# Experts of a 256-token encoder layer taken by token count, in steps of 96+32, 64+64 and four times 32 slots

## The chip, the cores and the metric
The kernel is one program on one core of a Trainium2 chip. The metric is the device time of an execution in microseconds. The program is written by hand: each engine has its own instruction stream, and the streams meet at semaphores only.

## What is computed
One encoder layer on x of 256 tokens by 1024 channels, all in float32:

```
h  = LN(x)
h1 = LN(alpha*h + Mixer(h))          # retention, neighbourhood attention, HGRN2, differential attention
scores = sigmoid(h1 @ w_router)      # 64 experts in 8 groups
# per token: the 4 best groups, in them the 8 best experts; their scores, normalised, times 2.5
routed = sum over a token's 8 experts e of
         c[token, e] * (silu(h1 @ w_e_gate[e]) * (h1 @ w_e_up[e])) @ w_e_down[e]   # 1024 -> 256 -> 1024
shared = (silu(h1 @ w_s_gate) * (h1 @ w_s_up)) @ w_s_down
out = LN(alpha*h1 + routed + shared)
```

An expert's three matrices are 3.15 MB, all 64 experts 201 MB. 256 tokens with 8 experts each make 2048 places, 32 for an expert on the mean.

## The kernel before
The mixer fills the first 345 us and isn't touched. Then comes the mixture of experts.

**Router.** TensorE computes the scores (line 750) and the shared expert's gate and up products, one per tile of 128 tokens (`dense_gate_up`, line 724). VectorE picks groups and experts (lines 1548 to 1592) and leaves the mask `chosen` and the weights `comb`. Five products of the mask with a triangle and with ones (lines 760 to 764) number each expert's tokens: `place` holds for each token and expert its slot (line 1616). `compare_group` (line 1621) compares places with slot numbers and gives `sel`, the 0/1 matrix from tokens to slots, for a group of two steps. The shared expert's down product (`dense_down`, line 740) runs beside it; then `gather` and step 0.

**Steps.** A step handles two experts with 64 slots each (`CAP`), one in output partitions 0 to 63 and one in 64 to 127. Its parts on TensorE, in order: `gate_up` (line 795), in two halves of four k each, in which tiles of 64 columns of the two experts take turns; half of the gather for the next group (line 776); the scatter of the step before (line 804); turning `sel` (line 845), slot weights (line 788), turning the hidden values (line 851); the other half of the gather; and the down product (line 867), in four groups of one product per expert. ScalarE computes the silu and copies high parts (lines 1129, 1137, 1143, 1147), VectorE the hidden values and low parts (lines 1634, 1692, 1702, 1705). There are 33 steps: 32 pairs of experts in their order, and a last one, the lanes.

**Lanes.** Up to two experts with more than 64 tokens get 64 more slots in step 32. VectorE finds them (lines 1642 on), and GpSimd fetches their weights a second time with indirect DMAs (`lane_rows`, line 1224), two experts whatever the counts are. If tokens are left even so, all engines run a fallback over 64 dense experts (`if_over`).

**Weights.** A ring holds two pairs (`gu`, `dn`). SyncE issues five DMAs for a pair (lines 363 and 367): gate and up for the first four k, the same for the last four, and down. Each waits until TensorE has used the part that it overwrites, two steps back (`gu_used`, `dn_used`). SyncE's queue is in order, so what is issued behind a wait waits too. Pairs 0 and 1 are loaded once the mixer's last product (`pe_used`) has freed the ring, after the shared expert's weights.

Of the kernel before, what the change touches and what calls it, by code (L numbers as in the profile page):

```python
# [38 lines left out]
PAIRS = N_EXPERTS // 2  # L39
LANES = 2  # L40
STEPS = PAIRS + 1
CAP = 64
COLS = N_EXPERTS + 4
# [6 lines left out]

def constants():
# [34 lines left out]
    own = (np.arange(4)[None, :] % 2 == p // CAP).astype(np.float64)  # L88
    slot = np.concatenate([np.tile(e, (P, 1)), np.tile(N_EXPERTS - 1 - e, (P, 1)), own, 2 * p, 2 * p + 1, p, 0 * p], 1)
# [41 lines left out]
def build(nc, A, out):  # L131
# [83 lines left out]
    slot_no = m.at(r_in + 10 * KB + 512, "slot_no", [P, 136])  # L215
    up_ones = m.at(r_in + 11 * KB + 512, "up_ones", [P, 2, P])
    tk = m.at(r_in + 12 * KB + 512, "tk", [P, 1024])
    comb = m.at(r_in + 16 * KB + 512, "comb", [P, NT, COLS])
    place = m.at(r_in + 17 * KB + 256, "place", [P, NT, COLS])
    comb_over = m.at(r_in + 18 * KB, "comb_over", [P, NT, 64])  # L220
    over = m.at(r_in + 18 * KB + 512, "over", [P, 8], mybir.dt.int32)
    lane_gu = m.at(r_in + 18 * KB + 544, "lane_gu", [P, LANES, 2], mybir.dt.int32)
    lane_dn = m.at(r_in + 18 * KB + 576, "lane_dn", [P, LANES, 1], mybir.dt.int32)
    lane_sel = m.at(r_in + 18 * KB + 640, "lane_sel", [P, LANES, 64])
    wc = m.at(r_in + 19 * KB + 256, "wc", [P, NT, STEPS, 4], F32R)
    hid = m.at(r_in + 21 * KB, "hid", [P, NT, HID])
    ident_r = m.at(r_in + 23 * KB, "ident_r", [P, P], F32R)
    sil = m.at(r_in + 32 * KB, "sil", [P, NT, HID])
# [33 lines left out]
    h1T_act h1T_dve logits scores_ready comb_ready mask_ready ranks ranks_read h1s_hi h1s_lo wc_hi wc_lo over_ready ident_ready  # L262
    ws_gu_landed ws_dn_landed sh_gate_up sh_silu sh_hid sh_turned sh_hidT sh_down
    gu0_landed0 gu0_landed1 gu1_landed0 gu1_landed1 dn_landed0 dn_landed1 lanes_ready lane_gu0 lane_gu1 lane_dn
# [63 lines left out]
    def _(sp):  # L328
# [23 lines left out]
        def expert(w, e):  # L352

            return w[0, bass.ds(e, 1)].rearrange("a r c -> (a r) c")

        def pair_of(w, q):

            return w[0, 2 * q:2 * q + 2] if isinstance(q, int) else w[0, bass.ds(q * 2, 2)]

        def load_gate_up(q, s, h):  # L360
            for j, name in enumerate(("w_e_gate", "w_e_up")):
                src = pair_of(A[name], q).rearrange("e (p h k) c -> p e h (k c)", h=2, k=4)[:, :, h]
                sp.dma_start(gu[s][h][:, :, j].rearrange("p e k c -> p e (k c)"), src).then_inc(gu_landed[s][h], 16)

        def load_down(q, s):
            src = pair_of(A["w_e_down"], q).rearrange("e (p j) c -> p e (j c)", j=2)
            sp.dma_start(dn[s][:].rearrange("p e j c -> p e (j c)"), src).then_inc(dn_landed[s], 16)

        def load_pair(q, s):
# [15 lines left out]
        for q in range(2):  # L385
            for h in range(2):
                load_gate_up(q, q, h)
            load_down(q, q)
        with sp.Fori(1, PAIRS // 2) as i:
            for s in range(2):  # L390
                load_pair(i * 2 + s, s)
# [4 lines left out]
        with if_over(sp):  # L396
            with sp.Fori(0, N_EXPERTS) as e:
                sp.wait_ge(S["fb_down"], e + 1)
                for j, name in enumerate(("w_e_gate", "w_e_up")):
                    sp.dma_start(fb_gu[:, j].rearrange("p k c -> p (k c)"),  # L400
                                 expert(A[name], e).rearrange("(p k) c -> p (k c)", k=KD)).then_inc(S["fb_landed"], 16)
                sp.dma_start(fb_dn[:].rearrange("p j c -> p (j c)"),
                             expert(A["w_e_down"], e).rearrange("(p j) c -> p (j c)", j=2)).then_inc(S["fb_landed"], 16)
# [9 lines left out]
    def _(pe):  # L413
# [339 lines left out]
        for t in range(NT):  # L753
            dense_gate_up(t, ws_gu).then_inc(S["sh_gate_up"], 1)
# [9 lines left out]
        mm(ps[:, 0, 128:192], ones, msk1, start=False, stop=True).then_inc(S["ranks"], 1)  # L764
# [18 lines left out]
        def sum_weights(q, r):  # L783

            for t in range(NT):
                w = wc[:, t].rearrange("p q c -> p (q c)")
                w = w[:, 4 * q:4 * q + 4] if isinstance(q, int) else w[:, bass.ds(q * 4, 4)]
                last = mm(ps[:, Y_BANK, 256:260], own_sel(r, t), w, start=t == 0, stop=t == NT - 1)  # L788
            return last

        def gate_up(r, h):

            for k in range(4):
                for e in range(2):
                    last = mm(ps[CAP * e:CAP * (e + 1), G_BANK, :].rearrange("p (j c) -> p j c", j=2),  # L795
                              xg[r // 2][:, 4 * h + k, (r % 2) * P + CAP * e:(r % 2) * P + CAP * (e + 1)],
                              gu[r % 2][h][:, e, :, k, :], start=h == 0 and k == 0, stop=h == 1 and k == 3)
            last.then_inc(gu_used[h], 1)

# [8 lines left out]
        def step(q, r, fills, first=False, last=False):  # L808

            s = r % 2  # L810
# [5 lines left out]
            if last:  # L816
                pe.wait_ge(S["lane_gu0"], 16 * 2 * LANES)
            else:
                pe.wait_ge(gu_landed[s][0], fills * 32)
            gate_up(r, 0)  # L820
            if first:
                pe.wait_ge(S["wc_lo"], 1)
                sum_weights(0, 0).then_inc(S["weights_summed"], 1)
            if last:
                pe.wait_ge(S["lane_gu1"], 16 * 2 * LANES)
            else:
                pe.wait_ge(gu_landed[s][1], fills * 32)
            gate_up(r, 1)

            nxt = 1 - r // 2  # L830
            if not last:
                if r % 2 == 0:
                    pe.wait_ge(S["sel_ready"], fills + 1)
# [12 lines left out]
            if not last:  # L846
                turned = sum_weights(q + 1, (r + 1) % 4)
# [5 lines left out]
            if not last:  # L853
# [3 lines left out]
            if last:  # L857
                pe.wait_ge(S["lane_dn"], 16 * LANES)
            else:
                pe.wait_ge(dn_landed[s], fills * 16)  # L860
                pe.wait_ge(S["cw_parts"], q + 2)
# [896 lines left out]
```

## Time and profile before

| | us |
|---|---|
| median of 3 runs | 908.58 (907.64 to 909.28) |
| the profiled execution, its own time | 907.69 |
| its span | 905.9 |
| TensorE busy | 854.1 (94%), 5064 products |
| VectorE, ScalarE busy | 365.1 (40%), 258.0 (28%) |
| HBM read | 266.65 MB |

The profile's page gives busy times and a chain of work that ended last; in it TensorE has 87% of the span. Line 795 alone, the experts' gate and up products, is 25% of the chain, line 867, the down products, 13%. Times in the rows are microseconds from the start of the span, where a unit isn't given. PE is TensorE's products, PEld its weight loads, DVE VectorE, ACT ScalarE, POOL GpSimd, SPq SyncE's queue of instructions. A float32 product is recorded as two instructions with a weight load each.

### The profile page before, as it was taken

The numbers are of one execution on the slowest core, as the hardware profiler recorded it, in microseconds if no ns is written. First come the engines' busy times: TensorE is split into PE (matmuls) and PEld (weight loads), VectorE is DVE, ScalarE is ACT, GpSimd is POOL, SyncE is SP. The second block draws the span as 40 slices with busy tenths as digits, with TensorE's granted clock in tenths as the row PEclk, the third lists the DMA queues.
The fourth block names the chain that finished last, engine by engine and source line by source line (L and its number), as shares of the span: only waits on it lengthen the run. The fifth ranks groups of instructions, "written<-read, shape, count | busy, mean of one in ns | idle before, by whom it ended". The sixth has DMA issues, their size and how long they took to land.

```text
span 905.9 us, 12555 instructions
## 1 busy us (share of the span) xinstructions
PE 854.1 (94%) x5064; PEld 567.7 (63%) x5064; DVE 365.1 (40%) x589; ACT 258.0 (28%) x389; POOL 82.6 (9%) x53
## 2 busy tenths in 40 slices
PE   2999998999998996999999999999999999999993
PEld 1999986999998975554545454545454545454541
DVE  5555847646563766542212221222122212221215
ACT  2445355874552422111111111111111111111110
POOL 1010003011452530000000000000000000000300
PEclk9999998999998997899999999999999999999997
DMA  9965444442432558849999999999999999999961
GB/s 323 281 232 177 142 139 138 129 152 94 140 120 67 186 215 298 345 136 416 408 416 411 416 411 415 412 415 411 415 412 413 413 414 413 414 413 414 412 261 47
DMA packets 74595, 269.27 MB, mean 297 GB/s; under 512 B 8768, under 2 KB 9664, under 8 KB 65344
## 3 DMA queue, kind: packets, MB, share of 16 engines
q1 hardware_dynamic: 67200, 256.40, 73.3%
q10 hardware_dynamic: 5920, 6.08, 2.4%
q0 software_dynamic: 1440, 6.29, 1.7%
q8 instruction: 26, 0.43, 0.2%
q14 instruction: 9, 0.07, 0.0%
HBM read 266.65 MB, written 2.10 MB: 297 GB/s over the span
## 4 chain that ended last, share of the span: by engine, by line
PE 87%; DVE 7%; ACT 2%; POOL 1%; DMA 1%; issue 1%; SPq 0%; ACTq 0%; DVEq 0%; POOLq 0%
PE ps L795 25%; PE ps L445 13%; PE ps L867 13%; PE ps L776 8%; PE ps L804 7%; PE ps L435 4%; PE ps L692 3%; PE ps L711 2%; PE ps L724 2%; PE ps L602 2%; DMA rawL<-in_w_in 1%; PE ps L851 1%; DVE wlo L1248 1%; POOL accS L319 1%; ACT whi L925 1%
## 5 line engine op out<-in xcount | busy, mean ns | idle before, releaser
L795 PE MATMUL ps<-gu,xg 128*64 128x512 f32 x1056 | 232.5, 592 | 0.8 <-issue 0.8
L795 PEld LDWEIGHTS ps<-gu,xg 128*64 128x64 f32 x1056 | 75.9, 137 | 150.4 <-issue 150.4
L445 PE MATMUL ps<-aT,whi 128*128 128x256 f32 x800 | 152.5, 289 | 4.1 <-DVE aT L1273 4.1
L445 PEld LDWEIGHTS ps<-aT,whi 128*128 128x128 f32 x800 | 129.2, 196 | 5.7 <-DVE aT L1273 4.5
L1248 DVE TENSOR_TENSOR wlo<-rawL,whi 128x2048 fp32r<-128x2048 f32 x43 | 99.7, 2320 | 55.2 <-ACT whi L925 55.1
L867 PE MATMUL ps<-dn,hidT 128*64 128x512 f32 x528 | 120.6, 598 | 0.6 <-ACT hidT L1147 0.6
L445 PE MATMUL ps<-aT,wlo 128*128 128x256 f32 x400 | 114.7, 287 | 0.0
L1702 DVE SCALAR_TENSOR_TENSOR hid<-ps,small,sil 128x256 f32<-128x256 f32 x33 | 16.0, 485 | 194.6 <-ACT sil L1143 194.6
L925 ACT CAST whi<-rawL 128x2048 fp32r<-128x2048 f32 x43 | 81.8, 1908 | 40.1 <-DMA rawL<-in_w_in 17.4
L776 PEld LDWEIGHTS ps<-sel,h1s 128*128 128x128 f32 x544 | 69.4, 191 | 26.6 <-issue 26.4
L1692 DVE TENSOR_TENSOR ys<-ps,ys 128x512 fp32r<-128x512 f32 x66 | 45.7, 692 | 94.5 <-ACT ys L1137 94.5
L776 PE MATMUL ps<-sel,h1s 128*128 128x256 f32 x544 | 81.9, 294 | 0.0
L445 PEld LDWEIGHTS ps<-aT,wlo 128*128 128x128 f32 x400 | 78.5, 196 | 0.0
L867 PEld LDWEIGHTS ps<-dn,hidT 128*64 128x64 f32 x528 | 35.2, 136 | 61.3 <-issue 57.1
L1137 ACT CAST ys<-ps 128x512 fp32r<-128x512 f32 x66 | 38.7, 586 | 118.3 <-PE ps L867 118.3
L1143 ACT ACTIVATE sil<-ps 128x256 f32<-128x256 f32 x33 | 12.7, 386 | 203.4 <-PE ps L795 203.4
L804 PE MATMUL ps<-ys,selT 128*128 128x512 f32 x264 | 66.6, 394 | 0.3 <-DVE ys L1692 0.3
L804 PEld LDWEIGHTS ps<-ys,selT 128*128 128x128 f32 x264 | 47.4, 189 | 10.8 <-DVE ys L1692 1.5
L1224 POOL DMA_INDIRECT gu<-in_w_e_gate,lane_gu x4 | 4.0, 999 | 499.9 <-PE ps L795 499.0
L435 PE MATMUL ps<-whi,aT 128*128 128x512 f32 (+1 forms) x160 | 48.3, 379 | 0.0
L1705 DVE CAST selT<-ps 128x256 fp32r<-128x256 f32 x33 | 14.0, 426 | 74.6 <-PE ps L788 73.3
L435 PEld LDWEIGHTS ps<-whi,aT 128*128 128x128 f32 x160 | 29.8, 193 | 7.1 <-issue 2.0
(246 smaller groups left out, 864.2 us busy)
## 6 DMA issues: line engine op xcount, KB each, us to landing
gu<-in_w_e_gate SPq DMA_DIRECT2D x64, 1024.0 KB, 12.1
gu<-in_w_e_up SPq DMA_DIRECT2D x64, 1024.0 KB, 15.5
dn<-in_w_e_down SPq DMA_DIRECT2D x32, 2048.0 KB, 13.8
rawL<-in_w_in SPq DMA_DIRECT2D x36, 512.0 KB, 5.1
rawL<-in_w_gate SPq DMA_DIRECT2D x32, 512.0 KB, 4.2
rawL<-in_w_out SPq DMA_DIRECT2D x8, 512.0 KB, 4.2
rawL<-in_w_br_diff SPq DMA_DIRECT2D x4, 512.0 KB, 4.3
xin<-in_x SPq DMA_DIRECT2D x2, 512.0 KB, 6.6
```

Source lines behind the costliest of these rows:

```text
L435: last = mm(ps[:, bank, off:off + width], aT[:, a, 4 * half + k, t * P:(t + 1) * P], wv[w][:, k, c0:c0 + width], start=first, stop=half == ...
L445: last = mm(ps[:, bank, off:off + TOKENS], wv[w][:, k, c0:c0 + P], aT[:, a, 4 * half + k, :], start=first, stop=half == 1 and k == 3 and ( ...
L602: last = mm(ps[:, 4 + d, c * TOKENS + t * P:c * TOKENS + t * P + P], logf[:, t, d * 256 + c * P:d * 256 + c * P + P], seg0[:, d, t] if lv ...
L692: last = mm(ps[:, bank, (dt % 2) * TOKENS:(dt % 2 + 1) * TOKENS], wv[w][:, j, dt * P:(dt + 1) * P], yT[:, a, 2 * c + j, :], start=c != 4 a ...
L776: last = mm(ps[:, bank, k * 2 * P:(k + 1) * 2 * P], h1s[:, a, t, 2 * kk + k, :], sel[:, group, t], start=t == 0 and a == 0, stop=t == NT - ...
L795: last = mm(ps[CAP * e:CAP * (e + 1), G_BANK, :].rearrange("p (j c) -> p j c", j=2), xg[r // 2][:, 4 * h + k, (r % 2) * P + CAP * e:(r % 2 ...
L804: last = mm(ps[:, 2 * t + half, :], selT[:, parity, t], ys[:, a, half * 512:(half + 1) * 512], start=False, stop=a == 1, skip_group_check= ...
L867: down = mm(ps[CAP * e:CAP * (e + 1), Y_BANK + half, :], hidT[:, 0, j, CAP * e:CAP * (e + 1)], dn[s][:, e, j, half * 512:(half + 1) * 512] ...
L925: nc.scalar.copy(whi[:, n % 3], rawL[:, n % 3]).then_inc(S["hi_done"], 1)
L1137: nc.scalar.copy(ys[:, 0, half * 512:(half + 1) * 512], ps[:, Y_BANK + half, :]).then_inc(S["y_hi"], 1)
L1248: V.tensor_tensor(wlo[:, n % 3], rawL[:, n % 3], whi[:, n % 3].bitcast(F32), ALU.subtract).then_inc(S["lo_done"], 1)
L1692: V.tensor_tensor(ys[:, 1, half * 512:(half + 1) * 512], ps[:, Y_BANK + half, :], ys[:, 0, half * 512:(half + 1) * 512].bitcast(F32), ALU. ...
```

## The change
- **Order.** After the rank products TensorE also counts each expert's tokens with experts on partitions (output column 192). VectorE ranks the experts by count, largest first, with ties by number; experts 0 to 3 are kept in front. It builds a permutation matrix `perm`. TensorE turns the tokens' numbers and weights (four transposes), multiplies them with `perm`, and so puts them into the order of places (semaphore `placed`); it also gives the list `order` of expert numbers, which VectorE writes as integers. `dense_gate_up` of token tile 1 now stands behind the rank products, and `dense_down` waits for `place_read`.
- **Places.** 28 steps: 22 pairs of 64+64 slots; two wide steps, of the largest two experts after the first four with 96 slots each and the smallest two with 32 each; four quads of 32 slots by four experts. A product of a wide step is three tiles, of 64, 32 and 32 columns, the first two with the same expert; of a quad, four tiles of 32.
- **Weights.** Each expert has its own DMAs: ten for a pair, twenty for a quad. SyncE loads expert numbers from `order` into registers (`value_load`), before a step's first wait. A quad fills the whole ring. Its loads wait for the step before; the first quad's for the two steps before, part by part.
- **Start.** Pair 0 goes into the upper half of the ring once the last split is done (`lo_done`), ahead of the shared expert's weights; pair 1 behind them.
- **Gone.** The lanes: their VectorE work, GpSimd's ten fetches and step 32. The fallback stays, for counts over the slots of a place.

```diff
+TILES = (((0, 64, 0), (64, 64, 1)),
+         ((0, 64, 0), (64, 32, 0), (96, 32, 1)),
+         ((0, 32, 0), (32, 32, 1), (64, 32, 2), (96, 32, 3)))
...
+        def load_pair(q, k, first):
+            who = [expert_at(first + x) for x in range(2)]
             for h in range(2):
                 sp.wait_ge(gu_used[h], q + (-1))
-                load_gate_up(q, s, h)
+                for x in range(2):
+                    load_gate_up(who[x], k, x, h)
             sp.wait_ge(S["dn_used"], q + (-1))
-            load_down(q, s)
+            for x in range(2):
+                load_down(who[x], k, x)
+        def load_quad(q):
+            who = [expert_at(first_place(q) + x) for x in range(4)]
+            free = (q - 1, q) if q == N_PAIR + N_WIDE else (q, q)
+            turn = (q % 2, 1 - q % 2)
+            for h in range(2):
+                for n, k in enumerate(turn):
+                    sp.wait_ge(gu_used[h], free[n])
+                    for x in range(2):
+                        load_gate_up(who[2 * k + x], k, x, h)
+            for n, k in enumerate(turn):
+                sp.wait_ge(S["dn_used"], free[n])
+                for x in range(2):
+                    load_down(who[2 * k + x], k, x)
...
+        sp.wait_ge(S["lo_done"], NM)
+        load_fixed(0)
         sp.wait_ge(S["br_read"], 12)
...
+        load_fixed(1)
+        sp.wait_ge(S["order_ready"], 1)
...
-        def gate_up(r, h):
+        def gate_up(r, h, kind):
             for k in range(4):
-                for e in range(2):
-                    last = mm(ps[CAP * e:CAP * (e + 1), G_BANK, :].rearrange("p (j c) -> p j c", j=2),
+                for c, w, j in TILES[kind]:
+                    x = j if kind == QUAD else 2 * (r % 2) + j
+                    last = mm(ps[c:c + w, G_BANK, :].rearrange("p (j c) -> p j c", j=2),
...
+        mm(ps[0:64, 0, 192:193], msk0, ones[:, 0:1], start=True, stop=False)
+        mm(ps[0:64, 0, 192:193], msk1, ones[:, 0:1], start=False, stop=True).then_inc(S["ranks"], 1)
+        dense_gate_up(1, ws_gu).then_inc(S["sh_gate_up"], 1)
+        pe.wait_ge(S["numbered"], 1)
+        for a, src in enumerate((number, comb)):
+            for t in range(NT):
+                last = nc.tensor.transpose(ps[0:64, 1, (2 * a + t) * P:(2 * a + t + 1) * P], src[:, t], ident[:])
+        last.then_inc(S["by_expert_turned"], 1)
         pe.wait_ge(S["scores_ready"], 1)
         dense_turn(S["sh_hid"], S["sh_turned"], 1)
+        pe.wait_ge(S["perm_ready"], 1)
+        pe.wait_ge(S["by_expert_ready"], 1)
+        for a in range(2):
+            for t in range(NT):
+                mm(ps[:, 2 + a, t * 64:(t + 1) * 64], by_expert[0:64, a, t], perm[0:64], start=True, stop=True)
+        mm(ps[0:1, 2, 256:320], expert_col, perm[0:64], start=True, stop=True)
+        mm(ps[0:1, 2, 320:384], count_col, perm[0:64], start=True, stop=True).then_inc(S["placed"], 1)
         pe.wait_ge(S["ws_dn_landed"], 16)
-        pe.wait_ge(S["ranks_read"], 1)
+        pe.wait_ge(S["place_read"], 1)
+        pe.wait_ge(S["wc_hi"], 1)
         dense_down(ws_dn, S["sh_hidT"], 1, first=True).then_inc(S["sh_down"], 1)
```

## Rows read from the trace of the kernel before

**Rows 1.** Windows: length, busy (instructions) of PE, PEld, DVE, ACT, POOL; clock; DMA; GB/s.

```profile
500.00:600.00 100.00, 100.00 (x522) 50.89 (x520) 22.98 (x51) 16.46 (x33) 0.00 (x0) 1.00 1.02 414
...
800.00:860.00 60.00, 60.00 (x312) 30.01 (x310) 14.08 (x30) 9.90 (x20) 7.76 (x8) 1.00 1.02 413
```

**Rows 2.** Timeline of one step on TensorE: start, us, what, [idle before].

```profile
603.31 7.04 PE L795 MATMUL ps<-gu,xg 128*64 128x512 f32 x32
...
609.32 0.14 PEld L795 LDWEIGHTS ps<-gu,xg 128*64 128x64 f32 x2 [0.29 <-issue]
610.28 1.02 PEld L776 LDWEIGHTS ps<-sel,h1s 128*128 128x128 f32 x8 [0.81 <-issue]
...
613.76 1.03 PEld L776 LDWEIGHTS ps<-sel,h1s 128*128 128x128 f32 x8
...
614.92 0.20 PEld L867 LDWEIGHTS ps<-dn,hidT 128*64 128x64 f32 x4
...
618.41 7.04 PE L795 MATMUL ps<-gu,xg 128*64 128x512 f32 x32
```

**Rows 3.** Chain of waits from router to step 1: start, us, what.

```profile
363.82 15.55 PE ps L724 x32
...
380.43 0.28 PE ps L732 x2
...
381.26 7.10 PE ps L740 x16
...
393.02 3.65 PE ps L795 x16
...
407.19 6.87 PE ps L795 x32
```

**Rows 4.** Timeline of the last step.

```profile
875.10 7.04 PE L795 MATMUL ps<-gu,xg 128*64 128x512 f32 x32
...
885.24 3.65 PE L867 MATMUL ps<-dn,hidT 128*64 128x512 f32 x16 [0.55 <-ACT hidT L1147]
...
887.27 0.59 ACT L1137 CAST ys<-ps 128x512 fp32r<-128x512 f32 x1 [2.17 <-PE ps L867]
```

**Rows 5.** Groups by line, the whole run: busy us, mean ns, idle before.

```profile
L795 PE MATMUL ps<-gu,xg 128*64 128x512 f32 x1056 | 232.5, 592 | 0.8 <-issue 0.8
```

**Rows 6.** SyncE's waits after 380; median landing near 500, then 830.

```profile
SPq L363 <- PE ps L795: 186.7, 60, 31.6
...
gu<-in_w_e_up SPq DMA_DIRECT2D x5, 1024.0 KB, 13.9
...
gu<-in_w_e_up SPq DMA_DIRECT2D x6, 1024.0 KB, 17.1
```

**Rows 7.** Timeline of VectorE, last splits and the router's end.

```profile
331.28 4.49 DVE L1248 TENSOR_TENSOR wlo<-rawL,whi 128x2048 fp32r<-128x2048 f32 x2 [1.12 <-ACT whi L925]
...
381.19 0.23 DVE L1616 TENSOR_SCALAR place<-tk 128x128 f32<-128x128 f32 x1
381.45 0.69 DVE L1621 TENSOR_TENSOR sel<-slot_no,place 128x512 fp32r<-128x512 f32 x1
382.06 0.29 DVE L1627 TENSOR_TENSOR wc<-comb,wc 128x128 fp32r<-128x128 f32 x1
```

**Rows 8.** The lanes' last fetch, its window, and a register load of SyncE.

```profile
861.70 0.94 POOL L1224 DMA_INDIRECT dn<-in_w_e_down,lane_dn  x1 [0.30 <-issue]
...
860.00:870.00 10.00, 10.00 (x52) 4.85 (x49) 1.18 (x2) 1.56 (x3) 1.88 (x2) 1.00 1.03 413
...
L315 SPq TENSOR_LOAD <-over x1: 477/477/477, 846.6 to 846.6; - x1
```

**Rows 9.** DMA issues of the page: count, KB each, us to landing.

```profile
rawL<-in_w_gate SPq DMA_DIRECT2D x32, 512.0 KB, 4.2
```

**Rows 10.** TensorE after it stood; windows as in rows 1.

```profile
351.39 1.97 PE L472 MATMUL ps<-ident,zz 128*128 128x128 f32 x8 [6.25 <-DVE zz L1266]
...
345.00:360.00 15.00, 7.33 (x33) 6.41 (x32) 9.87 (x15) 4.67 (x3) 2.12 (x2) 0.67 0.93 321
360.00:375.00 15.00, 15.00 (x41) 8.63 (x42) 11.09 (x44) 2.49 (x5) 0.00 (x0) 0.76 1.02 416
```

More of the change, by code:

```diff
@@ L87, in constants @@
     p, e = np.arange(P)[:, None], np.arange(N_EXPERTS, dtype=np.float64)
-    own = (np.arange(4)[None, :] % 2 == p // CAP).astype(np.float64)
-    slot = np.concatenate([np.tile(e, (P, 1)), np.tile(N_EXPERTS - 1 - e, (P, 1)), own, 2 * p, 2 * p + 1, p, 0 * p], 1)
+    rank, cap = places()
+    weight = np.where(e < FIXED, 0.0, N_EXPERTS)
+    order = np.where(e < FIXED, 512.0 * N_EXPERTS, 0.0) + N_EXPERTS - 1 - e
+    own = []
+    for tiles in TILES:
+        owner = np.zeros(P, int)
+        for c, w, j in tiles:
+            owner[c:c + w] = j
+        n = 2 * (1 + owner.max())
+        own.append((np.arange(n)[None, :] // 2 == owner[:, None]).astype(np.float64))
+    col = np.zeros((P, 3))
+    col[:64] = np.stack([e, weight, order], 1)
+    slot = np.concatenate([np.tile(np.concatenate([np.arange(96.0), rank, cap, weight, order]), (P, 1)), *own, col], 1)
     out = {
@@ L752, in _ @@
         pe.wait_ge(S["ws_gu_landed"], 32)
-        for t in range(NT):
-            dense_gate_up(t, ws_gu).then_inc(S["sh_gate_up"], 1)
+        dense_gate_up(0, ws_gu).then_inc(S["sh_gate_up"], 1)
         pe.wait_ge(S["mask_ready"], 1)
@@ L806, in scatter, with step @@
             return last
-        def step(q, r, fills, first=False, last=False):
-            s = r % 2
+        def step(q, r, fills, kind=PAIR, after=PAIR, first=False):
+            more = not isinstance(q, int) or q < STEPS - 2
+            last = isinstance(q, int) and q == STEPS - 1
             if not first:
@@ L852, in step @@
             turned.then_inc(S["hid_turned"], 1)
-            if not last:
+            if more:
                 pe.wait_ge(S["fill_act"], q + 3)
                 gather(nxt, 2 * (r % 2) + 1, X_BANK)
[L857 to L860, printed above, removed]
+            for k, n in fills:
+                pe.wait_ge(dn_landed[k], n * 32)
+            if not last:
                 pe.wait_ge(S["cw_parts"], q + 2)
@@ L1137, in outputs_high, with step @@
                 nc.scalar.copy(ys[:, 0, half * 512:(half + 1) * 512], ps[:, Y_BANK + half, :]).then_inc(S["y_hi"], 1)
-        def step(q, r, first=False, last=False):
+        def step(q, r, first=False):
             if not first:
@@ new lines, in _ @@
+        one(V.tensor_scalar(ahead[0:64], key[0:64], key_col, None, ALU.is_gt))
+        one(V.tensor_reduce(rank_col, ahead[0:64], AX.X, ALU.add))
+        V.tensor_scalar(perm[0:64], rank_row[0:64], rank_col, None, ALU.is_equal).then_inc(S["perm_ready"], 1)
+        dense_hidden(S["sh_silu"], S["sh_hid"], 1, None)
+        dve.wait_ge(S["placed"], 1)
+        numbers = ps[:, 2, 0:128].rearrange("p (t e) -> p t e", t=NT)
+        weights = ps[:, 3, 0:128].rearrange("p (t e) -> p t e", t=NT)
+        V.tensor_copy(order[0:1], ps[0:1, 2, 256:320]).then_inc(S["order_ready"], 1)
@@ L1655, in _ @@
-        one(last)
-        both = tk[:, 520:776].rearrange("p (v t e) -> p v t e", v=LANES, t=NT)
-        for v in range(LANES):
-            last = V.scalar_tensor_tensor(out=both[:, v], in0=next_place, scalar=-float(CAP), in1=lane_sel[:, v].unsqueeze(1).to_broadcast([P, NT, N_EXPERTS]),
-                                          op0=ALU.add, op1=ALU.mult)
-        one(last)
-        one(V.tensor_reduce(tk[:, 776:780], tk[:, 520:776].rearrange("p (x e) -> p x e", e=N_EXPERTS), AX.X, ALU.add))
@@ L1662, in _ @@
-        one(V.tensor_scalar(place[:, :, N_EXPERTS:N_EXPERTS + LANES].rearrange("p t v -> p v t"),
-                            tk[:, 776:780].rearrange("p (v t) -> p v t", v=LANES), -1.0, None, ALU.add))
-        for v in range(LANES):
-            last = V.tensor_tensor(both[:, v], comb[:, :, 0:N_EXPERTS], lane_sel[:, v].unsqueeze(1).to_broadcast([P, NT, N_EXPERTS]), ALU.mult)
-        one(last)
-        one(V.tensor_reduce(tk[:, 780:784], tk[:, 520:776].rearrange("p (x e) -> p x e", e=N_EXPERTS), AX.X, ALU.add))
@@ L1693, in outputs_low, with step @@
                                 ys[:, 0, half * 512:(half + 1) * 512].bitcast(F32), ALU.subtract).then_inc(S["y_lo"], 1)
-        def step(q, r, group=None, first=False, last=False):
+        def step(q, r, group=None, after=PAIR, first=False):
             if not first:
```

311 lines of the change are left out of this document (164 added, 147 removed).

## Prediction
> **What bounds the kernel now.** I read the windows first, then the groups by line, the timeline of one step, the queue's waits and landing times, and the chain of waits. From 500 to 860 us the windows show TensorE busy throughout at full clock and the DMA share at 1.02, 413 to 414 GB/s [rows 1]: both look full. Which of them sets the pace? The first gate/up product of a step starts at 603.31, the next at 618.41: 15.10 us [rows 2]. The first step that has weights long in place also takes that (it starts at 407.19 [rows 3], the last at 875.10 [rows 4]: 31 steps of 15.094 us). The gate/up products sat idle 0.8 us in all, for no DMA [rows 5]. So TensorE sets the pace. But a pair of experts is 6.29 MB, 15.2 us at 414 GB/s, and the median time to landing of the up weights rises from 13.9 us near 500 to 17.1 us near 830 [rows 6]. DMA is slower by 0.1 us a step and lives on a backlog: it is the second bound, right behind. SyncE waited 186.7 us for the gate/up products to free a buffer [rows 6].
>
> **The sum, up to the first step.** It is made against the profiled execution, span 905.9. The DMAs of pair 0 move ahead of those of the shared expert. They need the last low split, which ends at 335.8 [rows 7]; 6.29 MB from there run to about 353, and the 2 MB of the shared expert to 358 to 360, before their use at 363.8 [rows 3]. If that slips, each us counts once. Pair 1 lands before 381 as before. No gain: step 0 waits for the router, not for weights.
>
> The router's path gets longer. One token tile of the shared gate/up product (6.9 us, half of the 15.55 in [rows 3], whose beginning ran at half clock) moves behind the rank products, which costs nothing by itself. Two small counting products and their changes of tile width: +0.8, as five such products take 1.1 us. Then, in series: four transposes (0.7 with the change of width; the four of line 732 count 0.28 in the chain [rows 3], of smaller exposure), the silu of tile 1 and the ScalarE copy of 64x512 (0.6, the neighbours' 0.59 [rows 4]), meanwhile the hidden product and its turn, six products with perm (12 instructions by 0.11, and changes of width, 1.7), and on VectorE four small operations of 0.1 to 0.3, a compare of 0.69 and three more before place_read [rows 7]. Followed from 372.35 this puts dense_down's start at 387.2, where it stood at 381.26 [rows 3]: +6.0 us, bounds +4 (all overlaps well) and +9 (TensorE stands about 3 us at 384 and its clock falls for part of the 7.1 us). The DMA queue stands idle then; its next work is released by step 0's first half, so the loads start 6.0 later too. The lanes' some 25 VectorE operations after step 0's compare go away; they ran beside TensorE and were worth nothing.
>
> **Steps 0 to 21** keep their work: 15.094 us. Each pair is now ten DMAs of 0.5 and 1 MB for five, and two register loads; issues take 0.37 to 0.42 us each, so 5 us of 15, and a register load about 0.5 ([rows 8], bounds 0.3 to 1.5); queued behind them is only the next pair's first half, 3.6 us after the last issue, with over 5 us of backlog (13.9 to 17.1 less 5.1 for its own 2.1 MB and 2.9 of latency: 6 to 9 us, [rows 6]). Zero. Do smaller DMAs move less? GpSimd's ten lane fetches, 0.5 MB for gate and up, kept 413 GB/s [rows 8], so I keep 414. The Trainium skill (DMA: Bandwidth & Descriptors, Rules for kernel authors) asks for at least 1 MiB per DMA for full bandwidth; the lane fetches do not bear that out.
> Step 22 starts at 407.19 + 6.0 + 21 x 15.094 = 730.2.
>
> **The two wide steps** split each product into tiles of 64, 32 and 32 columns, in turn within each k. Two 64-column tiles run side by side now: weight loads come in pairs every 0.43 us, 16 such pairs for the gate/up products of a step [rows 2], and 32 instructions take 6.87 us, where 128-column ones take 0.444 each (7.10 by 16, [rows 3]). What a change of tile width does is in the same rows: the last pair of 64-column loads is at 609.32, so its products begin at 609.75 and stream until 610.18; the next, 128 wide, does not load its weights until 610.28, 0.81 us after the last load, where it is otherwise loaded ahead: 0.1 and the load's own 0.1. From 128 to 64 the load starts 0.13 after the last one ended (613.76 + 1.03, then 614.92). So at each change the array runs empty, about 0.17 us on the mean, and nothing overlaps across it. No row has 64 beside 32 columns on disjoint parts of the array. Ends: 0 (they run side by side, 0.86 us per k as now) and three tiles one after the other, 2.9 us per k. I take the value of the rows with a change: 2 x 0.857 for the 64 and then the two 32 together, + 2 x 0.17 = 2.05 us. Eight k of gate/up and four groups of down: + 12 x 1.19 = +14.3 us, a step of 29.4.
> A sentence of the Trainium skill that speaks against this change: "Changing tiling mode (not just tile) drains the TensorE" (TensorEngine Tiling (Array Packing), Key Properties), also where the columns are disjoint; by the rows alone that could be either.
>
> **The way to the four-expert steps.** A quad fills the whole ring. Its loads are in order: first half of two experts when step 22's first half of gate/up is done, then, in the same queue, a wait for step 23's. Between them lie 29.4 us now, and the queue has behind it only a backlog of some 8 us and 2.1 MB, 5 us: with the latency of a new start DMA stands idle near 18 us (4 if the wide steps cost nothing). Step 23 starts at 759.6, its first half ends at 767.8 (8.2 later). From there 48.2 MB are left (4 quads by 12.58 less 2.1): 116.5 us at 414 GB/s, + 2.9 from an issue to landing over a lone DMA's bytes (4.2 less 1.3, [rows 9]), + 0.9 as the last down load of the first quad waits for step 23's end at 789.0: last landing 888.1.
> A quad step's TensorE work, if four 32-column tiles run side by side as two do: 64 instructions in 6.9 us, the step 15.1 in 30.4 us of DMA. Hidden. Loads and products alternate at 0.11 us a pair at the least, so 64 can not be issued faster than about 7.0.
>
> **The end.** Before, the last down product starts at 885.24 and the span ends 20.66 later [rows 4]. After: 888.2 + 20.66 = 908.9. TensorE now pauses 6 us at a time; when it had stood 6.25 us up to 351.39 the granted clock went to 0.67 and 0.76 of full in the next stretches [rows 10]. Half clock is hidden in all but the last third of the last quad; +1 (0 to 8). Span 909.9. No lanes: the last step's weights and 6.29 MB (15.2 us) go, HBM read 260.4 MB; this is the true gain, and five steps less of TensorE (5 x 15.1, of which the quads can use nothing, as 64 experts still have to land). The profiled run is 907.69 for a span of 905.9, 1.8 outside, and 0.9 below the median: 909.9 + 1.8 + 0.9 = 912.6, +0.4%.
>
> **Rivals.**
> *Widths on disjoint columns run side by side* (other side). For it: two tiles of 64 do. Against: no width change in the trace is free. Wide steps are 15.1; step 23's first half ends at 748.8, last landing 868.2, span 890.0, time 892.7, 1.7% faster. It turns at a wide step of about 26 us: one us of each wide step's work puts 1.33 us on the end, so 3 to 4 us off each would bring it back to 908.6.
> *Four 32-column tiles run only two at a time*, because of weight loads or issue. Quad steps 25.4 us, still under DMA, but the last half of gate/up and the last down are 3.4 longer each: 916. If they don't overlap at all, 64 x 0.43 and 32 x 0.43 make steps of 46 us, TensorE bounds, about 1000.
> *Smaller DMAs cost 2%*: pairs are covered by backlog (landing may rise by some 9 us), 2.3 us on what follows: 915.
> *The change falls into its fallback*, 64 dense experts by 20.9 us (3 x 6.9 to 7.1), over 1300 us more. Routing the reference's own inputs gives counts of 31, 28, 27, 23 for experts 0 to 3, then 70 and 50 (96 slots), 49 to 28 in the 64-slot places and at most 27 where 32 slots are. It isn't taken.
>
> **Chances.** The array runs empty at each change of width 0.60 (own range 907 to 918, from the router's -2/+3, the width change 0.1 to 0.25, the tail); side by side 0.28 (889 to 898); two at a time 0.07; the rest 0.05. Within 0.2% (906.8 to 910.4; less can't be told from no change) falls 0.15 and below it 0.33 (0.28 and a tail of the first case), above it 0.52. Range 891 to 918: all between the two main cases, leaving the side by side case's lower end and the slow tails.
>
> **What would show it.** Weight loads of the wide steps: in groups with gaps of 0.1 to 0.2 us against threes every 0.43; gate/up of a wide step 16 us against 6.9. DMA share under 1 between about 750 and 770. 32-column loads four to 0.43 us. Step 0's gate/up at 399. The last landing near 888 and TensorE idle between its thirds. I am wrong if wide steps take 15 to 20 us, or if the pace of pairs changes.

## The result, and the profile after

The changed kernel takes 913.92 us (median of 4 runs, 913.31 to 915.64), the kernel before 908.38 (median of 4 runs, 907.64 to 909.28): a ratio of 1.0064, 95% interval 1.0046 to 1.0081. It is 0.6% slower. The forecast was 912.6. The profiled execution is 915.64 us for a span of 913.7, the highest of the four.

The page of the changed kernel. The row of forty figures after PE is TensorE's busy tenths in 40 equal slices of the span, GB/s what DMA moved in them. The x counts instructions, two for a float32 product (so were the 5064 of the kernel before).

```profile
span 913.7 us, 12541 instructions
PE 825.1 (90%) x4918; PEld 533.9 (58%) x4918; DVE 342.3 (37%) x533; ACT 245.0 (27%) x363; POOL 72.9 (8%) x43
PE   2999998999998996899999999999999999957563
GB/s 324 279 238 167 150 142 119 141 137 102 131 140 51 180 223 415 218 76 413 411 413 413 414 412 414 414 414 412 415 410 414 412 301 113 416 414 410 415 390 50
HBM read 260.48 MB, written 2.10 MB: 287 GB/s over the span
L891 PE MATMUL ps<-gu,xg 128*64 128x512 f32 (+1 forms) x1056 | 231.4, 655 | 32.9 <-DMA gu<-in_w_e_up 32.1
gu<-in_w_e_up SPq DMA_DIRECT2D x128, 512.0 KB, 11.6
```

TensorE has 29 us less work than before, 825.1 for 854.1. But its gate/up products, which waited for no DMA [rows 5], now stand 32.1 us waiting for one. The GB/s row says when the weights weren't moving: two slices of 22.8 us, 301 and 113, between full ones. Windows (length, busy of PE, PEld, DVE, ACT, POOL; clock; DMA share; GB/s) place it, and show the clock afterwards:

```profile
385.00:390.00 5.00, 4.32 (x5) 1.85 (x6) 1.11 (x4) 0.00 (x0) 0.00 (x0) 0.50 0.02 3
...
740.00:750.00 10.00, 10.00 (x43) 3.95 (x39) 0.48 (x1) 0.97 (x2) 0.00 (x0) 1.00 0.77 311
750.00:760.00 10.00, 10.00 (x37) 2.75 (x37) 2.04 (x5) 1.55 (x3) 0.00 (x0) 1.00 0.00 0
760.00:770.00 10.00, 10.00 (x31) 1.68 (x30) 0.69 (x1) 0.00 (x0) 0.00 (x0) 1.00 0.14 39
770.00:780.00 10.00, 10.00 (x48) 5.17 (x48) 1.82 (x6) 1.34 (x3) 0.00 (x0) 1.00 1.00 357
780.00:792.00 12.00, 12.00 (x72) 2.65 (x75) 2.00 (x3) 1.17 (x2) 0.00 (x0) 1.00 1.02 419
...
840.00:860.00 20.00, 15.09 (x86) 5.51 (x82) 1.14 (x4) 0.76 (x2) 0.00 (x0) 0.72 1.02 416
889.00:890.00 1.00, 0.55 (x5) 0.36 (x3) 0.42 (x1) 0.37 (x1) 0.00 (x0) 1.00 0.54 221
890.00:891.00 1.00, 0.00 (x0) 0.00 (x0) 0.00 (x0) 0.00 (x0) 0.00 (x0) 1.00 0.29 119
```

From 740 to 792 TensorE was full and at full clock. Its timeline (start, us, what, idle before): the products of the router's end, the two wide steps, the start of the first quad and the end.

```profile
382.91 0.27 PE L859 MATMUL ps<-tk 64*1 64x64 f32 x2
385.68 9.46 PE L819 MATMUL ps<-ws_dn,hidT 128*128 128x512 f32 x16 [2.50 <-DVE tk L1741]
...
399.80 0.65 PE L891 MATMUL ps<-gu,xg 128*64 128x512 f32 x2 [0.83 <-issue]
...
730.89 15.90 PE L891 MATMUL ps<-gu,xg 128*64 128x512 f32 x48
...
751.36 8.01 PE L964 MATMUL ps<-dn,hidT 128*64 128x512 f32 x24
759.30 15.95 PE L891 MATMUL ps<-gu,xg 128*64 128x512 f32 x48
...
786.79 0.62 PE L891 MATMUL ps<-gu,xg 128*32 128x512 f32 x2
...
891.37 5.34 PE L964 MATMUL ps<-dn,hidT 128*32 128x512 f32 x32 [1.82 <-DMA dn<-in_w_e_down]
```

And its weight loads, in a wide step and in a quad:

```profile
731.84 0.14 PEld L891 LDWEIGHTS ps<-gu,xg 128*32 128x32 f32 x4 [0.81 <-issue]
732.82 0.19 PEld L891 LDWEIGHTS ps<-gu,xg 128*64 128x64 f32 x2 [0.84 <-issue]
733.82 0.14 PEld L891 LDWEIGHTS ps<-gu,xg 128*32 128x32 f32 x4 [0.81 <-issue]
...
788.09 0.13 PEld L891 LDWEIGHTS ps<-gu,xg 128*32 128x32 f32 x4 [0.30 <-issue]
788.52 0.13 PEld L891 LDWEIGHTS ps<-gu,xg 128*32 128x32 f32 x4 [0.30 <-issue]
```

A pair step's gate/up was 7.04 us [rows 2]; a wide one is 15.9, for the same columns. Its loads repeat every 1.98 us (731.84 to 733.82), which is one k. Each group's loads wait 0.81 to 0.84 us, while the products of the group ahead stream: the 64-column tile runs alone, then the two of 32 together. In the quad four loads come every 0.43 us, so four tiles run together.

### The profile page after: what moved, and what is told of

Same layout as the page of the kernel before. It is cut to its first block, busy times and chain, and to the rows that moved or that the text cites. A ratio compares the mean times of both kernels' runs of the same rounds, so it can differ in the third digit from the quotient of the medians.

```text
span 913.7 us, 12541 instructions
## 1 busy us (share of the span) xinstructions
PE 825.1 (90%) x4918; PEld 533.9 (58%) x4918; DVE 342.3 (37%) x533; ACT 245.0 (27%) x363; POOL 72.9 (8%) x43
## 4 chain that ended last, share of the span: by engine, by line
PE 77%; DMA 7%; DVE 7%; SPq 4%; ACT 2%; issue 2%; POOL 1%; ACTq 0%; DVEq 0%; POOLq 0%
PE ps L891 22%; PE ps L524 13%; PE ps L964 11%; PE ps L870 6%; PE ps L904 5%; PE ps L514 4%; DMA gu<-in_w_e_up 3%; SPq L407 3%; PE ps L771 3%; DMA dn<-in_w_e_down 2%; PE ps L790 2%; PE ps L803 2%; PE ps L681 2%; DMA rawL<-in_w_in 1%; PE ps L819 1%
## 5 line engine op out<-in xcount | busy, mean ns | idle before, releaser
L891 PE MATMUL ps<-gu,xg 128*64 128x512 f32 (+1 forms) x1056 | 231.4, 655 | 32.9 <-DMA gu<-in_w_e_up 32.1
L891 PEld LDWEIGHTS ps<-gu,xg 128*64 128x64 f32 (+1 forms) x1056 | 67.3, 138 | 190.6 <-issue 190.6
L964 PE MATMUL ps<-dn,hidT 128*64 128x512 f32 (+1 forms) x528 | 112.7, 613 | 2.7 <-DMA dn<-in_w_e_down 2.7
L1767 DVE TENSOR_TENSOR ys<-ps,ys 128x512 fp32r<-128x512 f32 x56 | 38.8, 692 | 93.4 <-ACT ys L1243 93.4
L870 PEld LDWEIGHTS ps<-sel,h1s 128*128 128x128 f32 x448 | 57.1, 191 | 21.9 <-issue 21.7
L964 PEld LDWEIGHTS ps<-dn,hidT 128*64 128x64 f32 (+1 forms) x528 | 30.6, 130 | 63.8 <-issue 60.4
L870 PE MATMUL ps<-sel,h1s 128*128 128x256 f32 x448 | 67.3, 294 | 0.0
L1284 POOL TENSOR_TENSOR small<-small,pow_c 128x1 f32<-128x1 f32 (+1 forms) x9 | 11.3, 1251 | 656.0 <-DVE small L1348 584.1
L904 PE MATMUL ps<-ys,selT 128*128 128x512 f32 x224 | 56.7, 394 | 0.3 <-DVE ys L1767 0.3
L514 PE MATMUL ps<-whi,aT 128*128 128x512 f32 (+1 forms) x160 | 48.2, 378 | 0.0
L904 PEld LDWEIGHTS ps<-ys,selT 128*128 128x128 f32 x224 | 40.1, 189 | 10.4 <-issue 2.5
```

The costliest lines, as they stand in the source:

```text
L514: last = mm(ps[:, bank, off:off + width], aT[:, a, 4 * half + k, t * P:(t + 1) * P], wv[w][:, k, c0:c0 + width], start=first, stop=half == ...
L870: last = mm(ps[:, bank, k * 2 * P:(k + 1) * 2 * P], h1s[:, a, t, 2 * kk + k, :], sel[:, group, t], start=t == 0 and a == 0, stop=t == NT - ...
L891: last = mm(ps[c:c + w, G_BANK, :].rearrange("p (j c) -> p j c", j=2), xg[r // 2][:, 4 * h + k, (r % 2) * P + c:(r % 2) * P + c + w], gu[x ...
L904: last = mm(ps[:, 2 * t + half, :], selT[:, parity, t], ys[:, a, half * 512:(half + 1) * 512], start=False, stop=a == 1, skip_group_check= ...
L964: down = mm(ps[c:c + w, Y_BANK + half, :], hidT[:, 0, j, c:c + w], dn[x // 2][x % 2][:, j, half * 512:(half + 1) * 512], start=j == 0, sto ...
L1767: V.tensor_tensor(ys[:, 1, half * 512:(half + 1) * 512], ps[:, Y_BANK + half, :], ys[:, 0, half * 512:(half + 1) * 512].bitcast(F32), ALU. ...
```

## The experiments

**Equal widths in the wide steps (e1 in the expectations).** The 96-slot expert is cut into three tiles of 32.

```diff
-         ((0, 64, 0), (64, 32, 0), (96, 32, 1)),
+         ((0, 32, 0), (32, 32, 0), (64, 32, 0), (96, 32, 1)),
```

> The wide steps' tiles are 32, 32, 32 (the large expert) and 32 (the small one) where they were 64, 32 and 32. Theory (a change of tile width empties the array, also between disjoint columns): all four run side by side, gate/up 6.9 us for 15.7, the down product 3.6 for 7.9, a wide step 15.1 us for 28.3; step 23's first half ends 17.7 us earlier, and with it the last landing and the end: about 896 us. Rival (the extra tile costs, since it streams the same weights a second time): a fourth tile streams them a third time, the wide step stays at 28 us or more, 914 or above.

Measured 897.29 (895.50 to 899.14), ratio 0.9870, interval 0.9849 to 0.9891. Its timeline on TensorE, products and then weight loads:

```profile
733.52 7.07 PE L891 MATMUL ps<-gu,xg 128*32 128x512 f32 x64
...
748.62 7.05 PE L891 MATMUL ps<-gu,xg 128*32 128x512 f32 x64
...
733.97 0.13 PEld L891 LDWEIGHTS ps<-gu,xg 128*32 128x32 f32 x4 [0.30 <-issue]
734.40 0.13 PEld L891 LDWEIGHTS ps<-gu,xg 128*32 128x32 f32 x4 [0.30 <-issue]
```

A third more instructions do the same work in 7.07 us for 15.9, and the step takes 15.1 (733.52 to 748.62). This one line turns +0.6% into -1.3%. Counted from the first gate/up product to the last down product it saves 19.4 us (491.6 to 472.2). The two wide steps together take 30.2 us for 55.9, 12.9 less for each, so a microsecond of each is worth 1.51 at the end. The prediction had 1.33 at the end of step 23's first half, and 1.39 by its two totals (912.6 less 892.7, for 14.3).

**The change of width, or the overlap it costs (e2)?** All 64-column products of a half first, then all 32-column ones: two changes of width a half instead of eight (and the same in the down product).

```diff
+            for tiles in ((TILES[kind][:1], TILES[kind][1:]) if kind == WIDE else (TILES[kind],)):
+              for k in range(4):
-                for c, w, j in TILES[kind]:
+                for c, w, j in tiles:
...
```

> In the wide steps the 64-column products of a half (four k, or two j of the down product) come first and then all 32-column ones: two changes of width in such a group where there were 8 (gate/up) or 4 (down). Theory: what is lost is mostly the overlap (0.86 us per k) and not the change (0.1 to 0.2 us each): gate/up 14.4 us for 15.7, down 7.3 for 7.9, 911 to 912 us. Rival (each change is itself dear, and the tiles would overlap otherwise): gate/up below 9 us, 898 us.

Measured 911.94, one run. Gate/up of the first wide step takes 14.29 us, the step 26.25 (start to start):

```profile
733.34 14.29 PE L892 MATMUL ps<-gu,xg 128*64 128x512 f32 x48
...
759.59 5.92 PE L892 MATMUL ps<-gu,xg 128*64 128x512 f32 x18
```

Twelve changes less are worth 1.6 us of the 15.9, 0.13 each. The rest is 14.29 against 7.07: the 64-column products and the 32-column ones take turns on the array, each kind its own 7 us.

**Two tiles or three (e3)?** One tile of 64 and one of 32, on disjoint columns. Slots 96 to 127 are left out and slots 64 to 95 get the other expert's weights.

```diff
-         ((0, 64, 0), (64, 32, 0), (96, 32, 1)),
+         ((0, 64, 0), (64, 32, 1)),
```

> The wide steps have two tiles only, 64 and 32 columns, on disjoint columns; slots 96 to 127 of these two steps are left out, and slots 64 to 95 take the small expert's weights. Theory: the two widths don't overlap, gate/up stays near 15.7 us, the wide step at 28, 914 us. Rival (three tiles are one too many for the array or the issue): two tiles run as the pairs' do, gate/up 6.9 us, 896 us.

Measured 915.49, one run. Groups and loads of the wide step:

```profile
733.30 15.85 PE L891 MATMUL ps<-gu,xg 128*64 128x512 f32 x32
...
734.25 0.14 PEld L891 LDWEIGHTS ps<-gu,xg 128*32 128x32 f32 x2 [0.81 <-issue]
735.23 0.19 PEld L891 LDWEIGHTS ps<-gu,xg 128*64 128x64 f32 x2 [0.84 <-issue]
```

A third of the instructions less, and the time stays. So it is neither the number of instructions nor a third tile: it is one width beside another.

**The start (e4).** Pair 0's weights are loaded where they were before the change, behind the shared expert's.

```diff
-        sp.wait_ge(S["lo_done"], NM)
-        load_fixed(0)
...
+        load_fixed(0)
         load_fixed(1)
```

> Pair 0's DMAs go back to their old place, behind the shared expert's weights and together with pair 1. Theory (step 0 waits for the router's path): no difference, 914 us, TensorE's gate/up of step 0 at 399.8 as before. Rival (the early start is worth something, or its DMAs slow the router's loads): up to 3 us either way.

Measured 912.95 (911.69 to 914.35), ratio 1.0044, interval 1.0028 to 1.0061, which overlaps the changed kernel's. No gain and no loss from that edit can be told. Step 0 starts at 401.06 and not at the 399.8 expected; 0.9 of the 1.3 had arisen before the router (351.92 for 350.99, the mark explained in the next experiment).

**The router's wait, filled (e5 and e10).** One of the shared down product's two token tiles needs nothing of the order, so it runs ahead of the wait.

```diff
...
+        dense_down(ws_dn, S["sh_hidT"], 1, first=True, tiles=(0,))
         pe.wait_ge(S["place_read"], 1)
         pe.wait_ge(S["wc_hi"], 1)
-        dense_down(ws_dn, S["sh_hidT"], 1, first=True).then_inc(S["sh_down"], 1)
+        dense_down(ws_dn, S["sh_hidT"], 1, first=True, tiles=(1,)).then_inc(S["sh_down"], 1)
```

Once with equal widths (the first), once on the changed kernel alone (the second):

> As e1, and the shared expert's down product of token tile 0 no longer waits for place_read; it runs while VectorE works out the places. Theory (the router's path counts one to one, and 2.4 us of standing plus 2.4 us of half clock can be covered): step 0's gate/up 2.4 to 4.7 us earlier than in e1 (402.3), the end as much: 892.5 to 895 us. Rival (weights set the start of the steps, or DMA the end from elsewhere): 897 as e1.

> The changed kernel with nothing but the split of the shared expert's down product (e5's edit). Theory (the router's path is a term of its own, one to one to the end, wide steps or not): 4 to 6.5 us off 913.9, 907.5 to 910. Rival (with DMA idle for 19 us in the wide steps, an earlier step 0 is lost there): 914.

Measured 890.39 (890.33 to 894.54), ratio 0.9813, interval 0.9789 to 0.9838; and 909.12 (908.12 to 911.07), ratio 1.0013, interval 1.0004 to 1.0023. In the second the down product takes 7.13 us again, and step 0 starts 4.0 earlier than in the changed kernel:

```profile
384.03 7.13 PE L819 MATMUL ps<-ws_dn,hidT 128*128 128x512 f32 x16
...
395.83 3.65 PE L892 MATMUL ps<-gu,xg 128*64 128x512 f32 x16 [0.83 <-issue]
```

Its window from 385 to 390, where the changed kernel's clock was 0.50:

```profile
385.00:390.00 5.00, 5.00 (x13) 2.28 (x12) 2.00 (x6) 0.00 (x0) 0.00 (x0) 1.00 0.01 3
```

The edit is worth 4.8 us of the median (913.92 to 909.12), and 5.4 at the last down product (891.37 to 885.96). With equal widths it brought 6.9, more than the 4.7 expected, and there step 0 starts 6.35 earlier (402.33 to 395.98).

The mixer, which no kernel changes, ends up to 2.2 us apart from one profiled execution to another, and part of these differences is that. The product on the first token tile after the last wait of the mixer's normalisation (line 551, 472 before the change) serves as a mark: it starts at 351.39 in the kernel before, at 350.99 in the changed one, and between 351.60 and 353.17 in the others. From it to step 0's first product the kernel before takes 41.6 us. The eight kernels with the wait take 48.8 to 49.5, the four with the split 44.1 to 44.3. So the edit is worth 4.7 us on the changed kernel and 5.3 with equal widths, and both medians show it at the end, to within 1.6 us: what the router loses isn't made good later.

**The order of SyncE's queue (e6 and e11).** The first quad's loads are issued ring buffer by ring buffer (gate, up and down of two experts), not all first halves first.

```diff
+            if q == N_PAIR + N_WIDE:
+                for n, k in enumerate(turn):
+                    for h in range(2):
+                        sp.wait_ge(gu_used[h], free[n])
+                        for x in range(2):
+                            load_gate_up(who[2 * k + x], k, x, h)
+                    sp.wait_ge(S["dn_used"], free[n])
+                    for x in range(2):
+                        load_down(who[2 * k + x], k, x)
+                return
```

With equal widths, then on the changed kernel alone:

> As e1, and the first four-expert step's DMAs are issued buffer by buffer (gate/up halves and down of the two experts that step 22 frees, then the other two). Theory (the queue stands idle for 5.4 us in e1 around 750, since a wait for step 23 stands ahead of DMAs that could go): no idle time, the end 5 to 5.5 us earlier, 892 us. Rival (those DMAs only come earlier, and the last landing is set by TensorE's later releases): 897.

> The changed kernel with nothing but the first four-expert step's DMAs issued buffer by buffer (e6's edit). Theory (the wide steps' price is DMA's idle time, not TensorE's): some 4.2 MB, 10 us, move into the 19 us of idle time, and the end comes 10 us earlier though no wide step gets shorter: 904 us. Rival (TensorE is the bound after the wide steps as well): 914.

Measured 894.14 (892.52 to 894.68), ratio 0.9837, interval 0.9821 to 0.9854: 3.2 us gained where 5 to 5.5 were expected, and 3.3 between the first gate/up product and the last down product (472.2 to 468.9). And 915.10 (913.99 to 918.90), ratio 1.0086, interval 1.0064 to 1.0109: no gain in the median. (Its profiled execution, the fastest of its four, takes 489.2 us between those two products for 491.6. Two other kernels with wide steps of 28 us and the old order, e4 and e10, take 490.7 and 490.1, so between 0.9 and 2.4 us of this can be the order's.) That refutes my theory for the wide steps of 28 us, that the price is what SyncE's order keeps idle. Windows of this last kernel:

```profile
740.00:760.00 20.00, 20.00 (x78) 6.66 (x76) 2.52 (x6) 1.93 (x4) 0.00 (x0) 1.00 0.74 276
760.00:776.00 16.00, 16.00 (x51) 2.69 (x49) 0.69 (x1) 0.59 (x1) 0.00 (x0) 1.00 0.75 252
776.00:792.00 16.00, 16.00 (x96) 6.78 (x98) 3.81 (x8) 2.52 (x5) 0.00 (x0) 1.00 0.58 188
```

The standstill is gone, but a thin stretch has taken its place and reaches to 792. From 740 to 792 this kernel moves 5.5 + 4.0 + 3.0 = 12.6 MB, the changed kernel, by its windows above, 3.1 + 0 + 0.4 + 3.6 + 5.0 = 12.1: 0.46 MB, or 1.1 us. The ring is full in both. SyncE's rows, this kernel's first and the changed kernel's second, show what both wait for:

```profile
788.68 0.81 SPq L410 DMA_DIRECT2D dn<-in_w_e_down  x2
792.26 0.33 SPq L407 DMA_DIRECT2D gu<-in_w_e_gate  x1
```

```profile
777.31 11.36 SPq L410 DMA_DIRECT2D dn<-in_w_e_down  x4
791.45 0.33 SPq L407 DMA_DIRECT2D gu<-in_w_e_gate  x1
```

The first quad's last two down loads can't be issued before step 23's down product has freed their buffer (788.7 here), and the second quad's loads not before the first quad's own first half, which TensorE reaches at 787.60 here and at 786.79 in the changed kernel. Whatever the order, TensorE is 26 us late (steps of 28.4 and 27.5 for 15.1), and the second quad's loads hang on that. With wide steps of 15.1 us TensorE isn't late, and there the order is a loss of its own: the three windows of 5 us from 745 to 760 have 370, 120 and 301 GB/s, and with the new order 740 to 760 has 413 and 760 to 780 has 383.

**All at once (e7 and e9).** Equal widths, the split and the new order, and the final normalisation's vectors (1 MB) issued ahead of the quads (the first, whose lines these are), or behind the shared expert's down product (the second):

```diff
...
+        sp.wait_ge(S["sh_down"], 1)
+        for j, v in enumerate(("ln2_g", "ln2_b")):
+            sp.dma_start(ln2b[:, j], dram(A[v], 0, [[0, P], [1, D]])).then_inc(S["ln2_landed"], 16)
         for q in range(N_PAIR + N_WIDE, STEPS):
             load_quad(q)
...
```

> e1, e5 and e6 together, and the last layer norm's vectors (1 MB) loaded ahead of the four-expert steps and not behind the last down weights. Theory: the gains add, 5.4 + 2.4 to 4.7, and up to 1 for the vectors (their packets no longer run beside the last weights): 886 to 889 us. Rival (once the queue is never idle, DMA from step 0 on sets everything and the vectors' 2.5 us move in front of the last landing): 889 to 891.

> e1, e5 and e6 together as in e7, but the last layer norm's vectors are loaded before pair 2, right behind the shared expert's down product, while the queue is idle. Theory (from step 0's first half on DMA has no idle time, so 1 MB in that stretch costs 2.5 us, and ahead of it nothing): e5 (890.4) less 3.3 for the reorder, 887 us. Rival (e7's missing gain was not the vectors): 890 to 891.

Measured 891.03 (890.63 to 894.90), ratio 0.9818, interval 0.9794 to 0.9842; and 890.82 (888.67 to 892.36), ratio 0.9803, interval 0.9787 to 0.9819. Neither can be told from the 890.39 without the new order and the moved vectors. So the gains didn't add (886 to 889 were expected of the first, 887 of the second), and the second's rival came true: where the vectors stand wasn't the missing gain. From the first gate/up product to the last down product the first of the two takes 471.84 us, as the one without both (471.85), and the last kernel 470.25, though the new order alone took 3.3 off.

The bytes say how little the vectors can matter. Without both edits SyncE's loads have moved 189.59 MB when the last down product starts, in these two kernels 189.81: the vectors behind the last weights were moved before it but for 0.2 MB, or 0.5 us. A larger part is in how the last loads end. One microsecond close to the end, of the kernel without both edits and then of the first of these two:

```profile
865.00:866.00 1.00, 1.00 (x7) 0.83 (x6) 0.00 (x0) 0.00 (x0) 0.00 (x0) 1.00 1.00 410
```

```profile
865.00:866.00 1.00, 1.00 (x6) 0.82 (x5) 0.48 (x1) 0.12 (x1) 0.00 (x0) 1.00 0.52 205
```

In the kernel without both edits, where the vectors stand behind the last weights, DMA is full to within a microsecond of the product. In the first of these two it moves 295, 205, 74 and 25 GB/s in the four microseconds from 864, about 1 MB or 2.5 us less than full. With the 0.5 that is near the 3.3 that are missing. But no run separates the two, and in the changed kernel the rate falls off although the vectors stand behind, so this is argued and not shown.

The last kernel also needs 1.7 us longer from its last down product to the end (22.4 to 20.7). That is the clock. The last down product of the last kernel, then of the one without the new order and the moved vectors:

```profile
867.52 5.34 PE L975 MATMUL ps<-dn,hidT 128*32 128x512 f32 x32 [2.12 <-DMA dn<-in_w_e_down]
```

```profile
867.83 3.64 PE L965 MATMUL ps<-dn,hidT 128*32 128x512 f32 x32 [1.35 <-DMA dn<-in_w_e_down]
```

Over all the profiled executions this way from the last down product to the end has two values: 22.2 to 22.4 us where the down product falls into half clock (the changed kernel and five of the experiments), 20.6 to 20.7 where it doesn't (six of the experiments, and 20.66 before [rows 4]). The product waited 1.82 to 2.38 us for the last down weights in the first six, and 0.55 to 1.35 us in the other six and in the kernel before (0.55 [rows 4]), so the two go together; no run changes that wait alone, so it isn't shown to be the cause.

**What the quads are worth (e8).** Equal widths, but 30 pairs and 2 wide steps, no quads: 32 steps.

```diff
-N_QUAD = 4
+N_QUAD = 0
```

> As e1, but no four-expert steps: 30 pairs and 2 wide steps, 32 steps in all. Theory (five steps less of TensorE are worth next to nothing, as DMA is right behind): TensorE bound throughout, 32 x 15.1 us, last down product at about 879.7, 901 to 902 us, so the four-expert steps are worth 4 to 5 us of the 60 us of TensorE work that they take away. Rival (TensorE's steps are what counts): 60 us, 955 us.

Measured 898.95 (897.25 to 901.07), ratio 0.9886, interval 0.9870 to 0.9903, 1.7 us above the kernel with equal widths and quads; the quads were expected to be worth 4 to 5. Its last step:

```profile
868.40 7.08 PE L891 MATMUL ps<-gu,xg 128*32 128x512 f32 x64
...
878.55 3.64 PE L964 MATMUL ps<-dn,hidT 128*32 128x512 f32 x32 [0.55 <-ACT hidT L1253]
```

Here TensorE is never idle between steps and its clock stays full, and its last down product starts 4.0 us later than with quads (874.51). Of those 4.0 the kernel with quads gives 1.6 back, since its last down product falls into half clock (22.3 us to the end for 20.65). Their 60 us less of TensorE's work are worth so little because the same 64 experts must land, and DMA was right behind TensorE already.

## Why the prediction was right, and where it missed

**The widths, right.** I took 2.05 us per k from the rows where a width changes [rows 2]; it is 1.98, so a change costs (1.98 - 2 x 0.857)/2 = 0.13, not 0.17. Gate/up is 15.9 for 16.4 predicted, down 8.0 for 8.2, the first wide step 28.4 for 29.4 and the second 27.5. The kernel with equal widths shows the price of the step: 16.6 us of the median, +0.6% against -1.3%. The rule of the Trainium skill that changing the tiling mode drains TensorE (TensorEngine Tiling (Array Packing), Key Properties) holds here also for tiles on disjoint columns: 15.85 us for a tile of 64 beside one of 32, where two of 64 take 7.04.

**The router, right in size, not in shape.** The shared down product starts 4.4 us later than before (385.68 for 381.26 [rows 3]), 1.5 less than I followed. But TensorE had stood 2.50 us ahead of it, the granted clock was 0.50 from 385 to 390, the lower of its two levels (1.2 of 2.4 GHz), and it took 9.46 us for 7.10. I had that as the +9 end of the bounds. Step 0 starts at 399.80, +6.8 for the +6.0 predicted (393.02 [rows 3]). Counted from the mark at the end of the mixer it is +7.2, and +7.4 to +7.8 in the seven other kernels with this router code: over the sum, inside its bounds. What the +6.0 had at nothing is the clock, 2.4 us of the down product; the path up to its start was shorter than followed by 1.1, counted from the mark.

**The pairs, right.** Steps 1 to 21 take 15.10 us (413.97 to 731.06), with 0.5 MB loads at 412 to 414 GB/s and two register loads a step. The Trainium skill's rule of at least 1 MiB per DMA (DMA: Bandwidth & Descriptors, Rules for kernel authors) isn't borne out here: with 256 loads of 512 KB the rate stayed that of before.

**The idle stretch, right in length, wrong in what it costs.** It is 18.9 us (749.57 to 768.45) for the 18 predicted; the terms as the prediction states them, 29.4 less 8 and 5, plus 2.9 for the new start, add up to 19.3. The order of SyncE's queue does make this standstill: the new order took it away. But the step "then, in the same queue, a wait for step 23's" isn't what the end pays for, as I took it when I tested it: without the standstill only 1.1 us' worth of bytes more had moved by 792. Two limits lie that close together here, the queue's order and a ring of two pairs that is full while TensorE is 26 us late, and to take the first away leaves the second. The forecast survived because it took the bytes still to be moved after TensorE's release at 767, and the second limit leaves almost as many.

**The quads, right.** Four 32-column tiles run together. Their clock is 0.72 of full from 840 to 860, and a half of gate/up takes 5.5 to 6.4 us, for some 3.5 at full clock; it is hidden behind DMA, as I said.

**The last landing, missed by 3.2 us.** The last down product starts at 891.37 where I had 888.2 (885.24 before [rows 4]). Up to the end of step 23's first half the sum was good (767.2 for 767.8); from there it is 124.1 us for 120.3, 3.8 more. The step that failed is the term "48.2 MB are left": it leaves out the final normalisation's vectors, 1.05 MB. They are issued right behind the last down loads, and move beside them:

```profile
780.00:888.00 108.00, 75.00 (x455) 26.81 (x455) 11.38 (x24) 8.51 (x17) 0.00 (x0) 0.81 1.02 413
888.00:889.00 1.00, 1.00 (x7) 0.83 (x5) 0.06 (x1) 0.00 (x0) 0.00 (x0) 1.00 0.95 385
891.00:892.00 1.00, 0.63 (x8) 0.34 (x12) 0.00 (x0) 0.00 (x0) 0.00 (x0) 1.00 0.10 41
...
872.65 1.04 SPq L472 DMA_DIRECT2D ln2b<-in_ln_g  x1
873.74 1.05 SPq L472 DMA_DIRECT2D ln2b<-in_ln_b  x1
...
ln2b<-in_ln_g SPq DMA_DIRECT2D x1, 512.0 KB, 17.0
```

The first vector lands 17.0 us after its issue, at 889.7, ahead of the last down weights. With the windows shown above, 0.4 MB up to 770, 3.6 to 780, 44.6 to 888 and 0.7 behind it make 49.3 MB moved from 767.2 to the last down product, for the 48.2 counted: 2.7 us of the 3.8. The rest, some 1 us, is the start and the end of the transfers, for which the sum had 2.9 + 0.9: the rate from 770 to 780 was 357 GB/s at a full share, 1.4 us short of 414, and in the four microseconds from 888 DMA moves 385, 221, 119 and 41 GB/s, 1.6 us more than those bytes need at 413. The rate between, 413 GB/s, was as taken.

**The tail, mis-sized.** I gave the clock +1 (0 to 8); it is +1.6 here (22.3 for 20.66) and 0 in six of the experiments. The last landing's 3.2 and the tail's 0.6 make the span 913.7 for 909.9. The median of the four is 1.7 below the profiled run, where I had added 0.9 as in the kernel before; that hides 2.6 of the 3.8.

**The rivals.** Widths on disjoint columns don't run side by side, so that one falls. Equal widths do run so and give 897.3 where its sum had 892.7: 4.6 us too low, with the router's cost and the vectors' bytes among what it missed too, though inside its range of 889 to 898. Two at a time, slow small DMAs and the fallback weren't seen.

## What to carry to other kernels

Keep all tiles that are to share the array of one width: 96 columns as three of 32 rather than 64 + 32, even though it takes a third more instructions. Where TensorE and DMA are within a percent of each other, work taken from TensorE alone brings almost nothing, and a step that makes TensorE late stops the loads because the ring is full; the other order of loads tried here made good 1.1 us of bytes out of a standstill of 18.9. Count every transfer that shares the queue with the last one, also those that nobody waits for yet: 1.05 MB at 413 GB/s are 2.5 us. Where TensorE must wait for a value, put a part of an independent product in front of the wait: here half a down product saved 4.8 us, the wait and a stretch at half clock.

## What the hardware showed that I had not expected

- Two tiles on disjoint columns don't overlap if one is 64 and the other 32 wide: 1.98 us a k, where two of 64, or four of 32, take 0.86.
- After TensorE stood only 2.50 us (383.18 to 385.68) with lighter work before it, its granted clock was 0.50 from 385 to 390. In the four kernels where half the down product filled the wait it stayed at 1.00.
- In the quads, where TensorE stands 4 to 6.6 us at a time, half clock comes and goes: the mean granted clock is 0.72 from 840 to 860.
- DMA's rate falls off over the last 4 us of the last transfers rather than at once: 385, 221, 119 and 41 GB/s in the changed kernel.
